# Moving the V stores and the cache copies of a hybrid SSM and attention step

**Trace summary.** How to read it: one execution, slowest core, us unless ns; L and a number is a source line. 1 busy time by engine, 2 the same in 40 slices (tenths; PEclk the granted TensorE clock), 3 DMA queues, 4 the chain that set the end, 5 groups by cost and what they waited for, 6 DMA issues and landing times. The chain is left out here.

```text
span 1433.3 us, 28779 instructions
## 1 busy us (share of the span) xinstructions
PE 1317.6 (92%) x11781; PEld 1240.6 (87%) x11781; DVE 680.6 (47%) x1116; ACT 483.7 (34%) x833; POOL 483.6 (34%) x292
## 2 busy tenths in 40 slices
PE   4989879989989999999999998799978999898997
PEld 4888879989889999999999997799967778788785
DVE  5876678968702121211211003772147767675632
ACT  4333332235442222222222122333335444453531
POOL 2212210000024444444444342143346666565400
PEclk9999999999999999999999999999989999999999
DMA  8578984421233333333333324135477888885601
GB/s 195 92 128 118 139 143 120 139 97 36 64 83 103 96 103 100 113 95 103 96 104 95 100 76 103 46 90 167 126 242 253 275 276 287 265 287 159 241 21 45
DMA packets 248038, 194.21 MB, mean 135 GB/s; under 512 B 44752, under 2 KB 232040, under 8 KB 247184
## 3 DMA queue, kind: packets, MB, share of 16 engines
q1 hardware_dynamic: 247152, 159.48, 42.6%
q10 hardware_dynamic: 800, 33.53, 6.4%
HBM read 172.60 MB, written 53.87 MB: 158 GB/s over the span
## 5 line engine op out<-in xcount | busy, mean ns | idle before, releaser
L109 POOL TENSOR_TENSOR w_lo<-raw,w_hi 128x1024 fp32r<-128x1024 f32 x145 | 348.2, 2402 | 737.0 <-ACT w_hi L104 484.1
L167 PE MATMUL acc<-act_hi,w_hi 128*128 128x256 f32 x1728 | 352.3, 285 | 6.6 <-PEq L444 3.7
L167 PE MATMUL acc<-act_lo,w_hi 128*128 128x256 f32 x1728 | 350.9, 285 | 0.0
L167 PE MATMUL acc<-act_hi,w_lo 128*128 128x256 f32 x1728 | 350.3, 284 | 0.0
L167 PEld LDWEIGHTS acc<-act_hi,w_hi 128*128 128x128 f32 x1728 | 270.2, 190 | 8.8 <-issue 5.6
L167 PEld LDWEIGHTS acc<-act_lo,w_hi 128*128 128x128 f32 x1728 | 270.5, 190 | 0.0
L167 PEld LDWEIGHTS acc<-act_hi,w_lo 128*128 128x128 f32 x1728 | 270.5, 190 | 0.0
L104 ACT ACTIVATE w_hi<-raw 128x1024 fp32r<-128x1024 f32 x149 | 157.7, 1059 | 310.9 <-PE acc L167 250.0
L1396 DVE SCALAR_TENSOR_TENSOR sig<-acc,vec,sig 128x520 f32<-128x520 f32 x16 | 12.1, 759 | 289.4 <-PE acc L167 289.4
L2055 PE MATMUL acc<-act_hi,w_hi 128*128 128x256 f32 (+1 forms) x512 | 114.0, 305 | 9.8 <-ACTq L2375 9.2
L2055 PE MATMUL acc<-act_lo,w_hi 128*128 128x256 f32 (+1 forms) x512 | 106.4, 290 | 0.0
(11 more groups left out here) (324 smaller groups left out, 1960.2 us busy)
## 6 DMA issues: line engine op xcount, KB each, us to landing
raw<-a_w_glu SPq DMA_DIRECT2D x64, 512.0 KB, 4.0
s_kv<-cache_kv ACTq DMA_DIRECT2D x8, 4088.0 KB, 15.6
raw<-a_w_in SPq DMA_DIRECT2D x32, 512.0 KB, 4.3
raw<-b_w_in SPq DMA_DIRECT2D x32, 512.0 KB, 4.3
q_spread<-scratch_q SPq DMA_DIRECT2D x16, 768.0 KB, 7.3
raw<-a_w_out SPq DMA_DIRECT2D x16, 512.0 KB, 4.1
raw<-w_kv SPq DMA_DIRECT2D x16, 512.0 KB, 4.0
k_rows<-cache_kv SPq DMA_DIRECT2D x32, 256.0 KB, 8.0
```

Of the source, the lines that this page charges most:

```text
L109: pool.tensor_tensor(self.mem.wl[s][:, :, :], self.mem.raw[s][:, :, :], self.mem.wh[s][:, :, :].bitcast(F32), ALU.subtract).then_inc(self. ...
L167: ins = nc.tensor.matmul(mem.acc[a][:, 256 + lo:256 + hi], w[s][:, k, :], x[:, k0 + k, lo:hi], start=first and k == 0 and i == 0, stop=las ...
```

**Old kernel.**

| what | value |
|---|---|
| median of 3 runs | 1432.41 us (1428.78 to 1432.96) |
| the profiled execution | 1435.11 us, span 1433.3 us, mean granted TensorE clock 0.968 |
| TensorE busy over the span | 1317.6 us, 92% |
| outputs stage, 320 to 360 us | TensorE busy 40.00 of 40.00 us, DMA share 0.01 and 0.19 in the two halves |
| one step of that stage | about 5.5 us (products begin at 336.21, 341.69, 347.15 us) |
| mixer, 990 to 1030 us | TensorE busy 38.91 of 40 us, clock 1.00, DMA share 0.28 |
| mixer, 1030 to 1070 us | TensorE busy 29.11 of 40 us, clock 0.87, DMA share 0.84 |
| mixer, 1220 to 1250 us | TensorE busy 25.23 of 30 us, clock 0.89, DMA share 0.77 |
| cache copies | eight, issued from 1037.4 to 1277.9 us |

**Computes.**

```python
def shared_kv(x, kv_norm, w_kv):
    kv = rms_norm(x, kv_norm) @ w_kv
    return kv.reshape(bsz, seq_len, 2, N_HEADS, HEAD_DIM)

# prompt: the new K/V is an output as it is
kv_state = kv[:, seq_len - n_keep:]
# decode: 512 old rows and the new one; the last 512 are an output
kv_all = jnp.concatenate([kv_past.astype(kv.dtype), kv], axis=1)
kv_state = kv_all[:, kv_all.shape[1] - n_buf:]          # s_kv: (8, 512, 2, 16, 64)

def dilated_mixer_layer(x, attn_fn, norm_pre, w_in, w_out, norm_post):
    h = rms_norm(x, norm_pre)
    proj = h @ w_in                                     # q for 3 dilation groups, and the gate z
    ...
    o = jnp.einsum('gblh,gblhd->blhd', wgt, jnp.stack(outs))
    o = o.reshape(bsz, seq_len, ATTN_WIDTH).astype(x.dtype) * jax.nn.silu(z)
    return x + rms_norm(o @ w_out, norm_post)
```

**Change tried.** Four of the eight cache copies are issued by ScalarE in the outputs stage, at steps 0, 3, 6 and 9, instead of in the mixer. The other four are issued after q tiles 8, 13, 18 and 23, counted from 0 within the q tiles; before, all eight came after q tiles 2, 5, 8, 11, 14, 17, 20 and 23. SyncE stores V behind the weight load of tile Q0 + 7 instead of Q0 + 4. The first two loads of old K rows wait for the transposes of V instead of for the matmuls of the K/V tiles.

```diff
@@ outputs, scalar
                 copy_y(m)
+                if m % 3 == 0 and m // 3 < NS // 2:
+                    act.dma_start(ten["s_kv"][m // 3, 0:SEQ - 1, :, :, :],
+                                  ten["cache_kv"][m // 3, 1:SEQ, :, :, :]).then_inc(mem.cache_moved, 16)
                 if m:
                     gelu(m - 1)
@@ mixer
+    copy_at = {Q0 + 8 + 5 * i: NS // 2 + i for i in range(NS // 2)}
@@ mixer, sync
             def decode_rows(m):
                 f, s, i = m // 2, HALF * (m % 2), m % 2
                 if m < 2:
-                    sp.wait_ge(dn.unit_read, 2 * DT + 2)
+                    sp.wait_ge(t_full, 3 * DT)
...
+                if t == Q0 + 7:
+                    store_v()
                 if t == Q0 + 4:
-                    store_v()
                     decode_rows(0)
                     decode_rows(1)
@@ mixer, scalar
-                if t < Z0 and (t - Q0) % 3 == 2:
-                    s = (t - Q0) // 3
+                if t in copy_at:
+                    s = copy_at[t]
                     act.dma_start(ten["s_kv"][s, 0:SEQ - 1, :, :, :],
                                   ten["cache_kv"][s, 1:SEQ, :, :, :]).then_inc(mem.cache_moved, 16)
```

**After the run.** Faster: a run takes 0.61% less time than it did.

The changed kernel takes 1425.28 us (median of 14 runs, 1419.1 to 1427.94) against 1432.49 us (14 runs) before: a ratio of 0.9939, 95% interval 0.9926 to 0.9953, or 8.7 us less (0.0061 x 1432.49). The two medians alone lie 7.2 us apart. That is faster by less than one per cent, clear of the noise, and less so than the 12.4 us that were forecast.

A forecast was written before the change was run, and what follows sets the result against it. The prediction took TensorE to set the pace where the copies leave, waiting in the mixer only for late transfers. Its terms summed to 20 - 9 = 11 us less; it expected 1420 us, between 1408 and 1431.

The forecast's parts named there:

- The step that said the copy made this wait: Early mixer: a copy starting just before a store of q rows holds transfers; moving copies out removes TensorE's 9.6 us wait.
- The term for the other waits: Mixer: of TensorE's five shorter waits for GpSimd's scores, 16.0 us together, two should go, 6 us gained.
- The step behind it: Mixer: TensorE waits only when a late transfer reaches it through VectorE or GpSimd; no size of its own.
- The term for the clock: Mixer: 18 matmuls take 3.90 us after the long stall, later 2.41; three stalls fewer should gain 4 us.
- The terms against it: Mixer and outputs stage: costs of the moved V stores and copies, 9 us together, set against 20 us of gains.
- the V stores at their new place: Mixer: four stores of about 6 us each now stand directly ahead of the first spread of q, costing 4 us.
- the copies in the outputs stage: Outputs stage: a 15.6 us copy in front may hold one or two chunk loads, costing 2 us.
- the copy after q tile 18: Mixer: this copy is issued between a store of q and its spread, costing another 3 us.

**Why the prediction was right about the direction, and where its steps missed.**

The prediction was 1420 us, 12.4 us less than before (its own sum of terms gave 11 us), in a range of 1408 to 1431; measured were 1425.28 us, a ratio of 0.9939 or 8.7 us less. It saw the right stage and the right wait, and several of its terms were off.

**The main cause.** The gain is one wait of TensorE in the early mixer that is gone. In the kernel before TensorE stood idle for 9.58 us there, because a 512 KB weight load arrived 19.96 us after its issue began. Four V stores (4096 pieces of 512 bytes) and four loads of K rows were issued on SyncE's queue directly ahead of that load, and ScalarE issued a 4088 KB copy at 1037.4 us, 1.5 us before it. The next weight load took 11.8 us only to be issued, where the median is 0.37. The change moved both the copy and the V stores, and the wait is gone. TensorE's waits for the attention scores from GpSimd came to 18.54 us in four pieces against 25.63 in six, and the mixer, from its first q tiles to the end of the prompt's attention, took 300.94 us against 310.64.

**The step that said the copy made this wait.** The prediction put the early wait down to the copy and counted the V stores only as a cost at their new place. That half failed. With only the copies moved the kernel takes 0.9923 of the time before; with only the V stores moved and all eight copies left in the mixer it takes 0.9928, and in both the wait is gone. The whole change gives 0.9939, with an interval (0.9926 to 0.9953) that overlaps the others. The wait needed both: the V stores made SyncE reach the load 24.5 us into the mixer, just behind the copy, where with them moved away it reaches it at 19.4 us, ahead of the copy, and the load lands in 4.0 us; with the copies moved away the load goes out as late as before and lands in 7.3 us. Either move buys the gain, and no run shows that the second adds to it.

**How the two hold a load.** While the copy ran, the queue of the weight loads moved almost nothing. From 1046 to 1052 us of the kernel before, ScalarE's queue (q10, the copies) and SyncE's queue (q1) moved this: packets, MB, share of the 16 engines.

```profile
q10 hardware_dynamic: 34, 2.16, 98.4%
q1 hardware_dynamic: 35, 0.02, 1.2%
```

The packets of the copy are some 64 KB each (2.16 MB in 34), those of SyncE's queue some 0.6 KB. Beside a copy a spread of q (the reload of a pair's q rows over all partitions) took 15.15 us, without one 6.46. The Trainium skill, "DMA: Bandwidth & Descriptors", section "Queues, rings and completion order", says that each DMA engine serves the queues with work in turn and changes only at the end of a packet. By that rule, if a packet of the profile is one in the Trainium skill's sense, a queue of small packets gets little beside one of large packets until the copy ends. The trace agrees with that much: the delayed weight load landed at 1058.85 us, 21.4 us after the issue of the copy, which itself took 19.1 us. That it is strictly one packet for one is not shown: with only the V stores moved, SyncE's queue got 17 packets beside 47 of the copy from 1044 to 1052 us. That SyncE's full queue is what stretched the issue to 11.8 us is an inference from these rows; no run measures the queue.

**The term for the other waits, 6 us.** The prediction expected two of five shorter waits to go with four of the eight copies. One went (2.62 us), another grew from 3.00 to 3.94 us. The step behind it, that TensorE waits there only for a late transfer, was wrong for two of them: with no copy at all in the mixer two waits stay, 3.94 and 2.62 us, at the same places. In the kernel after, the first of the two ends before any copy of the mixer has been issued. The chain of waits without copies leads each of the two back to a spread of q that takes 6.92 and 6.99 us by itself, and for which VectorE sat idle (3.01 and 1.01 us) before it worked on; no run shortens the spread, so this rests on the chain.

**The term for the clock, 4 us.** The size came out, though it was worked out for three waits fewer, and only two went while two others grew. TensorE's busy time in the mixer fell from 275.24 to 271.27 us for the same 2740 matmuls, and the granted clock of the stretch rose from 0.95 to 0.97. The windows around the long waits show why. In the kernel before, the early wait, which the change removed, is followed by a clock of 0.50, which is the level of 1.2 GHz:

```profile
1064.20:1067.00 2.80, 2.80 (x13) 2.80 (x14) 0.02 (x1) 1.89 (x3) 2.60 (x4) 0.50 1.07 366
```

In the kernel after, the wait from 1220.3 to 1228.4 us is followed by 0.50 in the same way, and later by 1.00, the level of 2.4 GHz.

```profile
1220.30:1228.40 8.10, 0.00 (x0) 0.00 (x0) 6.17 (x15) 1.89 (x6) 1.70 (x3) 0.67 0.63 204
1228.50:1231.00 2.50, 2.50 (x12) 2.50 (x13) 2.39 (x6) 2.22 (x5) 2.30 (x4) 0.50 0.00 0
1236.00:1240.00 4.00, 4.00 (x48) 3.45 (x46) 3.71 (x9) 1.99 (x8) 1.32 (x2) 1.00 0.48 134
```

**The terms against it, 9 us.** For the V stores at their new place 4 us were put, and no wait shows there: the stores are issued from 1046.82 to 1053.8 us, the spread behind them lands 6.21 us later, and TensorE has no wait for the scores until the one that ends at 1092 us. For the copies in the outputs stage 2 us were put, and no cost shows: the stage takes 88.70 us against 89.30, though its chunk loads took up to 11.3 us. For the copy after q tile 18 3 us were put, since it starts between a store of q and its spread. That mechanism was right and its size too small: a wait of 3.95 us became 8.16. With that copy issued one tile later, behind the spread, the wait is gone, the mixer is 8.2 us shorter, and the kernel takes 0.9868 of the time before instead of 0.9939 with the change as made.

**The sum.** In the two profiles the waits for the scores fell by 7.1 us (25.63 to 18.54) and TensorE's busy time by 4.0, while its short waits for ScalarE's move of q rose by 1.4 us (9.2 to 10.6): 9.7 us, as the mixer's length shows. That the forecast sum of 11 us came out near is in part luck: the missing second small wait and the larger cost of the copy after tile 18 were offset by two costs that never came.

**What to carry to other kernels.**

A bulk copy on one queue and a burst of small pieces on another were harmless here each by itself, and together they made TensorE wait 9.58 us for a load; before moving both, move one, and look at the order in which the late load and the copy were issued. Put a bulk copy behind the transfer that the next step needs, not just ahead of it: here issuing it one tile, some 12 us, later decided over an 8 us wait. Look for a stage whose loads come well ahead of their use: the outputs stage here carried the bulk traffic for nothing, 242 GB/s against 53 in the same time.

**What the runs showed of the hardware that was not expected.**

The issue of a transfer on SyncE is not always short: 0.37 us is the median of the weight loads' issues, and one took 11.8 us beside a copy, with the V stores, the loads of K rows and another weight load ahead of it, and the store of q rows behind it in SyncE's order went out only at 1054.05 us, when it was done. The four copies in the outputs stage landed in 14.9 to 15.7 us each and slowed 584 KB loads from at most 4.8 to at most 11.3 us, while TensorE's busy time in that stage did not rise (84.05 against 84.62 us).
